# A decoder trunk on one core: page rows handed back in four groups, and the next sample's page scores ahead of the present sample's values

**Trace summary.** One profiled execution on the slowest core, in us unless ns is written; L12 is line 12 of the kernel. 1 busy time (PEld: TensorE's weight loads), 2 busy tenths in 40 slices (PEclk: granted clock), 3 DMA queues, 4 the chain that ended last, 5 costly groups with the idle time before them and its releaser, 6 DMA issues.

```text
span 2408.6 us, 46239 instructions
## 1 busy us (share of the span) xinstructions
PE 2257.9 (94%) x17559; PEld 2191.2 (91%) x17559; DVE 1779.1 (74%) x2798; ACT 996.9 (41%) x1491; POOL 417.4 (17%) x298
## 2 busy tenths in 40 slices
PE   7999997877799998999999999999899999999996
PEld 7999987655699997999999999999899999999995
DVE  5332267655442445999999999999998888999987
ACT  5222242243311233554444444445544544445543
POOL 2434353344244431300000000000000000000000
PEclk9999999898799998999999999999999999999998
DMA  6222343487432233334444443445766666666653
GB/s 242 88 86 88 94 138 107 156 264 262 169 90 89 85 113 130 147 130 156 154 157 155 156 144 143 157 152 203 212 166 163 173 173 177 174 179 175 164 128 120
DMA packets 108233, 364.84 MB, mean 151 GB/s; under 512 B 14449, under 2 KB 30866, under 8 KB 106706
## 3 DMA queue, kind: packets, MB, share of 16 engines
q1 hardware_dynamic: 92880, 307.60, 37.7%
q0 software_dynamic: 11472, 37.40, 7.7%
q10 hardware_dynamic: 3762, 18.21, 2.0%
HBM read 299.44 MB, written 63.71 MB: 151 GB/s over the span
## 4 chain that ended last, share of the span: by engine, by line
PE 55%; issue 26%; POOL 10%; DVE 6%; DMA 2%; ACT 1%; POOLq 0%; SPq 0%; DVEq 0%; ACTq 0%
PE psum L2479 26%; PE psum L2526 26%; POOL hl L592 9%; DMA page_rows<-in_pool_n 2%; PE psum L2311 1%; PE psum L2029 1%; PE psum L2203 0%; DVE square L1234 0%; DVE x_out L2016 0%; PE psum L2567 0%; DVE up_units L1755 0%; DVE rstd_x L1202 0%; DVE hl_sums L1771 0%; POOL page_rows L609 0%; PE psum L2336 0%
## 5 line engine op out<-in xcount | busy, mean ns | idle before, releaser
L2029 PE MATMUL psum<-xg,hl 128*128 128x272 f32 x4128 | 530.8, 291 | 31.7 <-DVE xg L1197 20.3
L2029 PEld LDWEIGHTS psum<-xg,hl 128*128 128x128 f32 x4128 | 526.9, 191 | 34.6 <-POOL hl L592 21.3
L1027 ACT CAST hl_blocks<-up_units 128x768 fp32r<-128x768 f32 x248 | 207.3, 836 | 589.7 <-PE psum L2526 314.2
L592 POOL TENSOR_TENSOR hl<-raw,hl 128x1024 fp32r<-128x1024 f32 x128 | 316.6, 2475 | 558.3 <-ACT hl L652 463.5
L2479 PE MATMUL psum<-x_terms,hl_blocks 128*128 128x272 f32 x1890 | 266.9, 288 | 0.5 <-DVE hl_blocks L1764 0.5
L1764 DVE TENSOR_TENSOR hl_blocks<-up_units,hl_blocks 128x768 fp32r<-128x768 f32 x248 | 236.7, 954 | 29.7 <-ACT hl_blocks L1027 29.6
L2479 PEld LDWEIGHTS psum<-x_terms,hl_blocks 128*128 128x128 f32 x1890 | 248.8, 188 | 0.7 <-DVE hl_blocks L1764 0.7
L652 ACT CAST hl<-raw 128x1024 fp32r<-128x1024 f32 x100 | 104.5, 1047 | 350.1 <-PE psum L2029 272.7
L625 POOL DMA_DIRECT2D x_keep<-down_out x31 | 26.5, 853 | 1210.5 <-DVE down_out L1947 1210.5
L2526 PE MATMUL psum<-hidden_terms,hl_blocks 128*128 128x272 f32 x1536 | 217.5, 289 | 8.3 <-DVE hidden_terms L1830 3.4
L2526 PEld LDWEIGHTS psum<-hidden_terms,hl_blocks 128*128 128x128 f32 x1536 | 202.4, 189 | 10.4 <-DVE hl_blocks L1764 2.7
(11 more groups left out here) (340 smaller groups left out, 3459.1 us busy)
## 6 DMA issues: line engine op xcount, KB each, us to landing
up_units<-in_w_stream SPq DMA_DIRECT2D x248, 512.0 KB, 3.8
raw<-in_w_stream SPq DMA_DIRECT2D x128, 512.0 KB, 3.5
page_cols<-in_pool_t SPq DMA_DIRECT2D x128, 192.0 KB, 5.5
h_keep<-hidden_out SPq DMA_DIRECT2D x32, 544.0 KB, 2.7
h_sums<-hidden_sums_out SPq DMA_DIRECT2D x32, 544.0 KB, 3.1
hidden_sums_raw<-h_sums SPq DMA_DIRECT2D x32, 544.0 KB, 5.4
x_keep<-down_out POOLq DMA_DIRECT2D x31, 544.0 KB, 6.0
page_rows<-in_pool_n POOLq DMA_DIRECT2D x128, 128.0 KB, 3.9
```

The source lines that it names most:

```text
L592: nc.gpsimd.tensor_tensor(HL[s % 2][:, 1, :, :], RAW[:, s, :, :], HL[s % 2][:, 0, :, :].bitcast(F32), ALU.subtract).then_inc(w_lo, 1)
L1027: nc.scalar.copy(HLA[r % 2][:, 0, :, :], UW[:, r % 4, 2:8, :]).then_inc(u_hi, 1)
L2029: last = mm(PSUM[:, s + half, 0:HALF], HL[slot][:, wp, blk, :], src[:, xp, k, HALF * half:HALF * (half + 1)], start=start and n == 0, stop ...
```

**Timings so far.**

| what | value |
|---|---|
| median of three runs | 2406.53 us (2395.07 to 2407.97) |
| the profiled execution's own time | 2410.26 us |
| its span in the trace | 2408.6 us |
| TensorE busy | 2257.9 us (94%) |
| VectorE / ScalarE / GpSimd busy | 1779.1 / 996.9 / 417.4 us |
| mean granted TensorE clock | 0.975 |
| `page_rows` loads | 128 of 128.0 KB, median 3.9 us to landing |
| `page_cols` loads | 128 of 192.0 KB, median 5.5 us to landing |

**Task.**

```python
def mla_sample_attend(q_abs, q_pe, kv_c, k_pe, past_c, past_pe):
    ...
    s_past = jnp.einsum('bqhr,bkr->bhqk', q_abs, past_c) + jnp.einsum('bqhd,bkd->bhqk', q_pe, past_pe)
    s_new = jnp.einsum('bqhr,bkr->bhqk', q_abs, kv_c) + jnp.einsum('bqhd,bkd->bhqk', q_pe, k_pe)
    s = jnp.concatenate([s_past, s_new], axis=-1).astype(jnp.float32) * MLA_SCALE
    ...
    p = jax.nn.softmax(jnp.where(visible, s, -jnp.inf), axis=-1).astype(kv_c.dtype)
    return (jnp.einsum('bhqk,bkr->bqhr', p[..., :P], past_c)
            + jnp.einsum('bhqk,bkr->bqhr', p[..., P:], kv_c))

past_c = cache_kv_latent[l, page_table].reshape(DB, past_len, KV_RANK)    # 256 wide
past_pe = cache_k_rope[l, page_table].reshape(DB, past_len, QK_ROPE)      # 64 wide
```

**Modification.** The row buffer is given back in four groups: after each quarter of the values' matmuls a new semaphore, `page_rows_used`, lets GpSimd load the four pages (one of each quarter of the buffer) that this quarter has read. The order of the loads follows the groups. On TensorE the next sample's page scores now come before the present sample's page values; on VectorE the scaling of the values moves behind the staging of the head's values and the next scores' maximum.

```diff
+        nat_used = sem("page_rows_used")
...
-                pool.wait_ge(pvs, b + 1)
-                for g in range(PAGES):
-                    pool.dma_start(NAT[:, g, :], pool_n[bass.ds(rows_of[g], 1), :, :]
-                                   .rearrange("a p n -> (a p) n")).then_inc(ld_nat, 16)
+                for kb in range(QUART):
+                    pool.wait_ge(nat_used, b * QUART + (kb + 1))
+                    for q in range(4):
+                        g = QUART * q + kb
+                        pool.dma_start(NAT[:, g, :], pool_n[bass.ds(rows_of[g], 1), :, :]
+                                       .rearrange("a p n -> (a p) n")).then_inc(ld_nat, 16)
...
-                dve.wait_ge(pvs, h + 2)
-                step(nc.vector.reduce_sum(ST[:, :], PSUM[:, 7, 300:302], AX))
-                step(nc.vector.reciprocal(SR[:, :], ST[:, :]))
-                ts(SO[:, :], PSUM[:, 7, 0:256], SR[:, :], None, ALU.mult).then_inc(s_rows, 1)
                 if left > 0:
                     dve.wait_ge(v_hi, h + 1)
                     tt(VH[:, 1, :, :], VV[:, :, bass.ds((h + 1) * 128, 128)], VH[:, 0, :, :].bitcast(F32), ALU.subtract)\
                         .then_inc(stg_v, 1)
                     sample_part_max(h + 1)
 
+                dve.wait_ge(pvs, h + 2)
+                step(nc.vector.reduce_sum(ST[:, :], PSUM[:, 7, 300:302], AX))
+                step(nc.vector.reciprocal(SR[:, :], ST[:, :]))
+                ts(SO[:, :], PSUM[:, 7, 0:256], SR[:, :], None, ALU.mult).then_inc(s_rows, 1)
...
             pe.sem_inc(pvs, 1)
+            pe.sem_inc(nat_used, 4)
...
+                if not final:
+                    page_scores(h + 1)
+
                 pe.wait_ge(pst, h + 2)
                 pe.wait_ge(ld_nat, (h + 1) * (16 * PAGES))
                 for kb in range(QUART):
                     for q in range(4):
-                        mm(PSUM[NS * q:NS * q + NS, 7, 0:256], PST[:, kb, NS * q:NS * q + NS],
-                           NAT[:, QUART * q + kb, :], start=kb == 0, stop=kb == QUART - 1 and q > 0)
+                        last = mm(PSUM[NS * q:NS * q + NS, 7, 0:256], PST[:, kb, NS * q:NS * q + NS],
+                                  NAT[:, QUART * q + kb, :], start=kb == 0, stop=kb == QUART - 1 and q > 0)
+                    last.then_inc(nat_used, 1)
                 mm(PSUM[0:NS, 7, 0:256], PNT[:, :], KNAT[:, :], start=False, stop=True).then_inc(pvs, 1)
-
-                if not final:
-                    page_scores(h + 1)
```

**Predicted.** The ring of page rows was taken to bound each turn: 17.1 us plus 0.6 for collisions gives 17.7, saving 2.5 us in each of seven turns, 17.5 in all. Predicted 2389 us, range 2379 to 2401.

**After the run.** Change in run time: +1.5%.

| | median | range | ratio to before, 95% interval |
|---|---|---|---|
| before | 2407.25 us (4 runs) | 2395.07 to 2410.27 | |
| after | 2440.66 us (4 runs) | 2436.37 to 2443.89 | 1.0148 [1.0118, 1.0179] |

The account below looks back on a forecast made before the run.

Parts of the forecast that it names:

- now fill TensorE's wait for rows: In each turn, page scores moved ahead of the values occupy TensorE while it waits for rows, 3.4 us a turn before.
- the ring of rows: Page-row buffer's cycle of loading and use in each turn: early release shortens it from 20.2 to about 17.1 us, still longest.
- TensorE 16.4: TensorE's need per turn: about 15.4 us of work plus 1.0 us of exposed wait for scaled values.
- queues 15.6: DMA queues' need per turn: 5.2 MB at 262 GB/s and a share of 0.78, some 15.6 us.
- 0.6 for collisions: Allowance of 0.6 us a turn, added because ring of rows, TensorE and queues are all close in length.
- The counter-case of the prediction: Columns land later, TensorE waits about 2 us for them each turn; turn 19.5 us, time 2402 us; no chance of its own.
- The exposed round trip for scaling the values: Scores no longer cover the trip through VectorE that scales the values, so every turn pays 1.0 us on TensorE.
- the forecast gain: Seven turns save 2.5 us each, 17.5 us in all, and nothing else in the kernel changes.

**Why the prediction was wrong.**

**The main cause of the loss is that the next sample's page scores stand ahead of the present sample's values on TensorE.** With those scores alone put back behind the values, and everything else of the change kept, the kernel took 2399.11 us in place of 2440.66; with the new order alone, rows released all at once as before, it took 2442.93.

**What the order does.** There is one buffer of page columns for the scores and one of page rows for the values, and both are loaded by the same DMA engines, 5.2 MB a turn. A buffer runs through a ring: its loads are issued, they land, TensorE uses the buffer, and the next loads are issued. With the scores first, the turn is the ring of the columns: in the profile after the change 9.2 us of issue, 8.9 until the last load lands and 5.4 of scores, 23.65 us together, where the ring of the rows had taken 20.2. The rows of that turn had landed by 557.0 us, before the columns at 557.9, but the values stand behind the scores in TensorE's program and could not start until 563.4. So both buffers stood full at once, and from 558.0 to 563.4 us the DMA share was 0.00. With the values first, their buffer goes back while the columns still arrive: in the kernel before, the share was 0.47 while the values of a turn ran, and with the four groups and the old orders it was 0.90 over a turn and the turn 17.2 us. There the row loads began 7.1 us ahead of the column loads, and the last column load took 5.8 us; with the scores first, the two began 1.2 us apart, and it took 8.9.

**The step that failed.** The prediction said that the page scores, moved ahead of the values, "now fill TensorE's wait for rows". They could not: they wait for the columns, which land last. It compared three lengths of a turn (the ring of rows 17.1 us, TensorE 16.4, queues 15.6) and added 0.6 for collisions, but its sum has no ring for the columns; their wait was put at nothing. That ring took 23.65 us. Most of it could be read from the kernel before, where one turn's column loads are

```profile
L483 SPq DMA_DIRECT2D page_cols<-in_pool_t x16: 332/333/858, 544.6 to 553.2; - x16
...
DMA to landing us min/median/max: 3.1/7.3/8.4
```

From first issue to last landing that is at most 17.0 us, and with 3.1 us of scores a ring of about 20 us, an estimate: no shorter than the 20.2 of the rows, so no gain was to be expected of the new order. The rest came with the change: later landing (18.0 us from first issue) and slow scores (5.4). The counter-case of the prediction did name the wait for columns, at 2 us a turn and 2402 us; it measured 40.2 us in seven turns, 5.7 each.

**The clock makes it worse.** After a wait of 6 us the scores ran at a granted clock of 0.50, the 1.2 GHz level, and took 5.4 us, where they took 2.8 at full clock with the four groups and the old orders; as they hold the columns' buffer, this lengthens the ring. With small matmuls ahead of the scores a turn with fast scores took 21.4 us, where turns of the change average 23.9, and the kernel took 2430.98 us. That is 9.7 of the 33 us, with the scores fast in four of seven turns only; 2.5 us in each of the six turns from first values to last would be about 15 us, an estimate. The Trainium skill, "TensorE: Matmul & The Clock Gate", section "Loop structure matters more than you think", names a long wait for DMA between matmuls as what makes TensorE run cold; the rows here agree.

**Sharing the DMA engines makes the ring long.** With the rows loaded once and used for all eight samples, so that seven samples' row loads are left out, the columns needed at most 12.1 us from first issue to last landing in place of 18.0, and their slowest load 4.0 us to landing where the last one had taken 8.9; the kernel took 2380.07 us in one run. The Trainium skill, "DMA: Bandwidth & Descriptors", section "Issuing engines are not separate DMA queues", says that transfers started by SyncE and GpSimd run on the same DMA engines and interleave; this run agrees.

**Where the 33 us lie.** The spans differ by 33.6 us. The first values start 11.7 us later (491.14 against 479.43 us): the first scores start 3.6 later, and the second sample's scores with their whole load now stand between first scores and first values (21.4 us against 13.2). The 3.6 are not shown to come of the change: in the seven traces of this case the first scores start anywhere from 466.2 to 469.8 us. The next six turns take 143.3 us against 119.5, 23.8 more. The last is 2.4 shorter (17.3 against 19.7). Together 33.1. The prediction counted turns alone, and gave the start of the pipeline no price.

**What was right.** The groups: with them alone the kernel took 2392.35 us, 0.9944 [0.9928, 0.996] of before, and the waits for rows fell from 24.0 to 2.5 us. That the turn, 17.2 us, agrees with the forecast ring of rows, 17.1, is luck: the chain of that run goes through the columns (about 8.6 us of issue, 5.8 until the last load lands, 2.8 of scores), and TensorE waited 17.0 us for columns in seven turns. In the new order they bring nothing that shows (2440.66 against 2442.93 us, with intervals that overlap), since the rows are not what the turn waits for. The exposed round trip for scaling the values was forecast at 1.0 us a turn and measured 7.8 in eight turns. So most of the forecast gain was there, 14.4 of 17.5 us, from one half of the change; the new orders of TensorE and VectorE together cost 48 us (2440.66 less 2392.35).

**What to carry to other kernels.**

Where two single buffers are filled by the same DMA engines, write the ring of each (use, issue, landing, use) before moving the uses, and let the engine that works in order first use, and so hand back, the buffer that lands first. Two uses put next to each other behind the later load leave the DMA engines idle for as long as the first of them takes (here 5.4 us a turn). A swap also has a price at the first turn, and an engine that has waited may run its next work, the very work that holds the buffer, at half clock.

**What the runs showed of the hardware.**

- TensorE's clock fell within these waits: in the turn at 558 us the window of the wait has a granted clock of 0.76, the scores behind it 0.50, and one 128x512 matmul of the scores took a median of 1061 ns against 592 in the turn at 541 us of the kernel before. With the groups alone, where the waits were 1.5 to 3.1 us, the window of a turn shows 1.00.
- The length of the wait alone did not decide it. With the groups alone the 16 instructions of the scores took 1.92 us behind a wait of 3.12 us (at 536.80) and 3.22, at a granted clock of 0.57, behind one of 2.84 (at 570.46); with the small matmuls ahead of them, 1.92 us behind a wait of 1.43 (at 575.43) and 3.61, at 0.51, behind one of 1.41 (at 596.81).
- The same 192 KB loads took at most 4.0 us to land in a turn without row loads, and up to 10.0 in a turn in which the 128 KB row loads, issued by GpSimd on another queue, ran beside them.
